# Cached-page attention with two sets of logit banks, the next step's logits issued before the present step's values, and page numbers read ahead of the waits

## What was changed

The step loops of all engines are unrolled. Logits get two sets of banks (0 to 2 and 3 to 5), transposed weights use banks 6 and 7, and the value products and their transposes reuse the step's logit banks. Query blocks and new keys get a second buffer; the page buffers stay as they are. TensorE now runs logits(g+1) before values(g) for g of 1 and 2, and each load queue issues keys(g+1) before values(g). ScalarE prepares queries two steps ahead, and VectorE starts the scores of the next step before it takes out the present step's result. The page loaders, here and in two functions of the second layer, read all numbers of a set into registers before they wait for the buffer and issue.

```diff
         def load_pages(eng, pages, g, s, to, src, sig, used=None):
 
+            numbers = []
             for p in range(NPG):
...
-                page = eng.value_load(cell, min_val=0, max_val=NPOOL - 1)
-                if p == 0 and used is not None:
-                    eng.wait_ge(*used)
+                numbers.append(eng.value_load(cell, min_val=0, max_val=NPOOL - 1))
+            if used is not None:
+                eng.wait_ge(*used)
+            for p, page in enumerate(numbers):
...
+                def z(g):
+                    b = 3 * (g % 2)
+                    return PS[:, b:b + 3, :].rearrange("p a n -> p (a n)")[:, 0:W]
...
+                    def keys(g):
+                        load_pages(eng, pages, g, s, K, io["sb_kT"], keys_in, (logit_ready.sem, logit_ready.at(g)))
+
+                    def values(g):
+                        load_pages(eng, pages, g, s, VV, io["sb_v"], values_in, (out_ready.sem, out_ready.at(g)) if g else None)
+                        new_values(g)
                     eng.wait_ge(stored.sem, stored.at(0))
-                    load_pages(eng, pages, 0, s, VV, io["sb_v"], values_in)
-                    new_values(0)
-                    with eng.Fori(1, STEPS) as g:
-                        load_pages(eng, pages, g, s, K, io["sb_kT"], keys_in, (logit_ready.sem, logit_ready.at(0) + g))
-                        load_pages(eng, pages, g, s, VV, io["sb_v"], values_in, (out_ready.sem, out_ready.at(0) + g))
-                        new_values(g)
+                    values(0)
+                    keys(1)
+                    for g in range(1, STEPS):
+                        if g + 1 < STEPS:
+                            keys(g + 1)
+                        values(g)
...
+                    logits(0)
+                    values(0)
+                    logits(1)
+                    for g in range(1, STEPS):
+                        if g + 1 < STEPS:
+                            logits(g + 1)
+                        values(g)
...
+                    queries(0)
+                    queries(1)
+                    for g in range(STEPS):
+                        softplus(g)
+                        if g + 2 < STEPS:
+                            queries(g + 2)
+                        weights(g)
...
+                    scores(0)
+                    for g in range(STEPS):
+                        exponents(g)
+                        turns(g)
+                        if g and g + 1 < STEPS:
+                            scores(g + 1)
+                        outs(g)
+                        if g == 0:
+                            scores(1)
```

More of the change, by code:

```diff
@@ L1242, in stick_sample @@
                 soft = free[:, 0:2 * W].rearrange("p (i n) -> p i n", i=2)
-                QB = free[:, 2 * W:2 * W + 256].rearrange("p (s a r) -> p s a r", s=2, a=4)
+                QBs = [q.rearrange("p (s a r) -> p s a r", s=2, a=4) for q in
+                       (free[:, 2 * W:2 * W + 256], gated_rows[:].rearrange("p i m n -> p (i m n)"))]
                 pT = OT[:, 4:8, :].rearrange("p k n -> p (k n)")[:, 0:(NPG + 1) * P]\
                     .rearrange("p (k r) -> p k r", r=P)
-                KN = OT[:, 4:8, :].rearrange("p k n -> p (k n)")[:, (NPG + 1) * P:(NPG + 1) * P + 8 * LS]\
-                    .rearrange("p (a k) -> p a k", a=4)
+                KNs = [OT[:, 4:8, :].rearrange("p k n -> p (k n)")[:, (NPG + 1) * P + 8 * LS * i:(NPG + 1) * P + 8 * LS * (i + 1)]
+                       .rearrange("p (a k) -> p a k", a=4) for i in range(2)]
                 of_query = pT[0:LS, 0, :]
                 earlier = pT[0:LS, 1, 0:LS]
-                BUILT = 5
-                z = PS[:, 0:3, :].rearrange("p a n -> p (a n)")[:, 0:W]
+                BUILT = 6
+                def z(g):
+                    b = 3 * (g % 2)
+                    return PS[:, b:b + 3, :].rearrange("p a n -> p (a n)")[:, 0:W]
                 block = stage.enter_context(nc.Block(no_gpsimd_drain=True))
@@ L1278, in _ @@
                     step = Chain(pool, pool_step)
-                    step(pool.memset(QB, 0.0))
+                    for q in QBs:
+                        step(pool.memset(q, 0.0))
                     step(pool.memset(of_query, 0.0))
@@ L1295, in _, with logits @@
                     nc.tensor.matmul(PS[:, 7, 0:LS], of_query, earlier, start=True, stop=True).then_inc(summed.sem, 1)
-                    with pe.Fori(0, STEPS) as g:
+                    def logits(g):
+                        QB, KN, b = QBs[g % 2], KNs[g % 2], 3 * (g % 2)
                         for s in (page_in[0], value_in[0]):
                             pe.wait_ge(s.sem, s.at(LOADED) + g * LOADED)
-                        pe.wait_ge(seq_ready.sem, seq_ready.at(1) + g)
+                        pe.wait_ge(seq_ready.sem, seq_ready.at(g + 1))
+                        if g >= 2:
+                            pe.wait_ge(out_read.sem, out_read.at(2 * g - 2))
                         for c in range(2):
@@ L1303, in _ @@
                                 for a in range(4):
-                                    nc.tensor.matmul(PS[32 * a:32 * a + 32, c, :], QB[:, s, a, :],
+                                    nc.tensor.matmul(PS[32 * a:32 * a + 32, b + c, :], QB[:, s, a, :],
                                                      K[s][:, 4 * c:4 * c + 4, a, :], start=(s == 0), stop=(s == 1))
@@ L1307, in _ @@
                             for a in range(4):
-                                mm = nc.tensor.matmul(PS[32 * a:32 * a + 32, 2, 0:LS], QB[:, s, a, :],
+                                mm = nc.tensor.matmul(PS[32 * a:32 * a + 32, b + 2, 0:LS], QB[:, s, a, :],
                                                       KN[:, a, LS * s:LS * s + LS],
@@ L1311, in _, with values @@
                         mm.then_inc(logit_ready.sem, 1)
-                        pe.wait_ge(weight_ready.sem, weight_ready.at(1) + g)
+                    def values(g):
+                        b = 3 * (g % 2)
+                        pe.wait_ge(weight_ready.sem, weight_ready.at(g + 1))
                         for n in range(2):
                             for p in range(4 * n, 4 * n + 4):
-                                mm = nc.tensor.transpose(PS[:, 3 + n, (p % 4) * P:(p % 4 + 1) * P],
+                                mm = nc.tensor.transpose(PS[:, 6 + n, (p % 4) * P:(p % 4 + 1) * P],
                                                          soft[:, 1, p * P:(p + 1) * P], ident[:])
                             mm.then_inc(turned.sem, 1)
-                        nc.tensor.transpose(PS[0:LS, 5, 0:P], soft[:, 1, PAST:W], ident[:]).then_inc(turned.sem, 1)
+                        nc.tensor.transpose(PS[0:LS, b + 2, 0:P], soft[:, 1, PAST:W], ident[:]).then_inc(turned.sem, 1)
                         for s in (page_in[1], value_in[1]):
                             pe.wait_ge(s.sem, s.at(LOADED_V) + g * LOADED_V)
-                        pe.wait_ge(turned_read.sem, turned_read.at(2) + 2 * g)
-                        pe.wait_ge(scaled.sem, scaled.at(2) + 2 * g)
+                        pe.wait_ge(turned_read.sem, turned_read.at(2 * g + 2))
+                        pe.wait_ge(scaled.sem, scaled.at(2 * g + 2))
                         for s in range(2):
@@ L1328, in _ @@
                                     v = VV[s][:, p, a * P:(a + 1) * P] if p < NPG else VN[s][:, a * P:(a + 1) * P]
-                                    mm = nc.tensor.matmul(PS[32 * a:32 * a + 32, 6, s * P:(s + 1) * P], w, v,
+                                    mm = nc.tensor.matmul(PS[32 * a:32 * a + 32, b, s * P:(s + 1) * P], w, v,
                                                           start=(p == 0), stop=(p == NPG))
                         mm.then_inc(out_ready.sem, 1)
-                        pe.wait_ge(keep_ready.sem, keep_ready.at(1) + g)
+                        pe.wait_ge(keep_ready.sem, keep_ready.at(g + 1))
                         for s in range(2):
-                            mm = nc.tensor.transpose(PS[:, 7, s * P:(s + 1) * P], out_rows[:, s, :], ident[:])
+                            mm = nc.tensor.transpose(PS[:, b + 1, s * P:(s + 1) * P], out_rows[:, s, :], ident[:])
                         mm.then_inc(tail_ready.sem, 1)
+                    logits(0)
[5 more added lines that the diff above has]
+                        values(g)
                 @block.scalar
@@ L1339, in _, with queries @@
                     step = Chain(act, act_step)
[L1340 to L1344, removed]
+                    def queries(g):
+                        QB, KN, at = QBs[g % 2], KNs[g % 2], 2 * LS * g + NPR
+                        if g >= 2:
+                            act.wait_ge(logit_ready.sem, logit_ready.at(g - 1))
+                        nc.scalar.activation(KN, KTT[:, :, at:at + 2 * LS], ACT.Copy)
                         for s in range(2):
@@ L1349, in _ @@
                                 last = nc.scalar.activation(QB[rows, s, :, c:c + LS],
```

(70 more changed lines are left out.)

## The computation

```python
def sb_mixer(q, k, v, q_base):
    ...
        z = jnp.einsum('bqhd,bkhd->bhqk', qi, k).astype(jnp.float32) * (dh ** -0.5)
        before = k_pos[None, :] < q_pos[:, None]
        log_keep = jnp.where(before, jax.nn.log_sigmoid(-z), 0.0)
        after = lax.cumsum(log_keep, axis=3, reverse=True) - log_keep
        w = jnp.where(before, jnp.exp(jax.nn.log_sigmoid(z) + after), 0.0)
        return jnp.einsum('bhqk,bkhd->bqhd', w.astype(v.dtype), v)
```

## The kernel as it stood

| | |
|---|---|
| Median time of three runs | 1882.5 us |
| Profiled execution: its own time / its span | 1891.73 us / 1890.1 us |
| TensorE busy over the span | 1681.6 us, 89% |
| VectorE / ScalarE busy | 804.9 us / 653.7 us |
| Bytes moved | 353.15 MB, 187 GB/s on average |
| Mean granted TensorE clock | 0.924 |

### Profiler output for the unedited kernel

How to read it: one execution, slowest core, us unless ns; L and a number is a source line. 1 busy time by engine, 2 the same in 40 slices (tenths; PEclk the granted TensorE clock), 3 DMA queues, 4 the chain that set the end, 5 groups by cost and what they waited for, 6 DMA issues and landing times. The chain is left out here.

```text
span 1890.1 us, 33624 instructions
## 1 busy us (share of the span) xinstructions
PE 1681.6 (89%) x13768; PEld 1507.7 (80%) x13768; DVE 804.9 (43%) x1046; ACT 653.7 (35%) x938; POOL 117.0 (6%) x242
## 2 busy tenths in 40 slices
PE   4999999975558999999999999979976677999999
PEld 3999999962345799999999999958753344699999
DVE  2434445232224444434544435234456554344434
ACT  3333334332211233333433334353355232233332
POOL 0000000012310000000000000032100122000000
PEclk9999999996775999999999999969978787999999
DMA  9596446358942554344763446064373564444330
GB/s 388 201 288 261 155 157 269 134 222 297 333 187 78 199 203 170 134 152 172 301 266 136 146 167 239 1 220 140 90 274 163 168 200 132 172 185 169 144 134 29
DMA packets 72420, 353.15 MB, mean 187 GB/s; under 512 B 11567, under 2 KB 36927, under 8 KB 56416
## 3 DMA queue, kind: packets, MB, share of 16 engines
q1 hardware_dynamic: 60880, 316.91, 45.4%
q0 software_dynamic: 11264, 33.76, 5.4%
q10 hardware_dynamic: 144, 0.59, 0.1%
HBM read 344.60 MB, written 18.03 MB: 192 GB/s over the span
## 5 line engine op out<-in xcount | busy, mean ns | idle before, releaser
L458 DVE TENSOR_TENSOR sb_Wlow<-sb_ring,sb_Whigh 128x2048 fp32r<-128x2048 f32 x158 | 362.0, 2292 | 412.4 <-ACT sb_Whigh L455 412.4
L455 ACT ACTIVATE sb_Whigh<-sb_ring 128x2048 fp32r<-128x2048 f32 x158 | 301.6, 1910 | 308.9 <-PE PS L546 183.5
L546 PE MATMUL PS<-sb_Hhigh,sb_Whigh 128*128 128x320 f32 x1344 | 226.0, 310 | 0.7 <-DVE sb_Wlow L458 0.7
L546 PE MATMUL PS<-sb_Hhigh,sb_Wlow 128*128 128x320 f32 x1344 | 224.4, 309 | 0.0
L546 PE MATMUL PS<-sb_Hlow,sb_Whigh 128*128 128x320 f32 x1344 | 224.4, 309 | 0.0
L546 PEld LDWEIGHTS PS<-sb_Hhigh,sb_Whigh 128*128 128x128 f32 x1344 | 203.6, 188 | 3.2 <-issue 2.2
L546 PEld LDWEIGHTS PS<-sb_Hlow,sb_Whigh 128*128 128x128 f32 x1344 | 204.2, 188 | 0.0
L546 PEld LDWEIGHTS PS<-sb_Hhigh,sb_Wlow 128*128 128x128 f32 x1344 | 204.1, 188 | 0.0
L650 ACT ACTIVATE sb_H<-PS 128x320 f32<-128x320 f32 x88 | 38.5, 437 | 411.2 <-PE PS L546 396.9
L693 DVE TENSOR_TENSOR sb_H<-sb_H,PS 128x320 f32<-128x320 f32 x88 | 42.9, 488 | 246.0 <-ACT sb_H L650 246.0
L546 PE MATMUL PS<-sb_Ghigh,sb_Whigh 128*128 128x320 f32 x704 | 119.1, 309 | 0.0
(11 more groups left out here) (424 smaller groups left out, 2085.9 us busy)
## 6 DMA issues: line engine op xcount, KB each, us to landing
sb_ring<-w_slots SPq DMA_DIRECT2D x119, 2048.0 KB, 8.6
sb_s_K<-sb_kT SPq DMA_DIRECT2D x32, 256.0 KB, 6.2
sb_s_K<-sb_kT POOLq DMA_DIRECT2D x32, 256.0 KB, 5.7
sb_s_V<-sb_v SPq DMA_DIRECT2D x32, 256.0 KB
sb_s_V<-sb_v POOLq DMA_DIRECT2D x32, 256.0 KB, 5.7
sb_KS<-slc_kT SPq DMA_DIRECT2D x64, 128.0 KB, 2.2
sb_C<-cmp_k POOLq DMA_DIRECT2D x32, 128.0 KB, 2.8
sb_C<-cmp_k SPq DMA_DIRECT2D x32, 128.0 KB, 2.6
```

Of the source, the lines that this page charges most:

```text
L455: nc.scalar.activation(Ws[0][:, b], columns, ACT.Copy).then_inc(high_done.sem, 1)
L458: nc.vector.tensor_tensor(Ws[1][:, b], columns, Ws[0][:, b], ALU.subtract).then_inc(low_done.sem, 1)
L546: mm = nc.tensor.matmul(to, Ws[w][:, b, q % KT, i, :], ins[x][:, q, :], start=(first and (w, x) == PASSES[0] and q == tiles[0]), stop=(las ...
```

## On the chip

About level: a run takes 0.41% more time than it did.

The changed kernel takes 1890.53 us (median of 20 runs) against 1883.37 us for the kernel before (20 runs): a ratio of 1.0041, 95% interval 1.0026 to 1.0057, so about 7 us slower. (Ratios here are estimated from the single runs and differ a little from the quotient of the medians.) The profiled executions don't show that sum: 1888.6 us of span after, 1890.1 us before. Single runs of the changed kernel lie between 1878 and 1903 us. So the stage that was changed is compared by its own stretch, from the first logits to the end of the last copy out of PSUM (the memory that TensorE writes its results to, and whose banks hold the logits).

The account below looks back on a forecast made before the run. It took page transfers, and when they may start, to bound the cached-page stage: holes of about 7 and 8 us and late values(0) move its end from 541 to near 549 us, giving 1891 us, range 1880 to 1899.

Parts of the forecast that it names:

- main reason: Cached-page stage: with single K and VV buffers, when transfers may start counts; keys(2) ahead of values(1) wait for logits(1).
- The holes: Cached-page stage: transfers stop about 7 us after keys(1) land, and about 8 us before values(3) start.
- The 2 us that it allowed: Both holes: about 2 us for transfers to start again after the products, logits(1) or those of step 2, end.
- The early page numbers: Start of the cached-page stage: values(0) about 5 us later, two or three surviving to keys(1); later waits win back a few at most.
- The size of the stage's loss: End of the cached-page stage: near 549 us instead of 541, with values(3) landing near 542.
- It expected nothing elsewhere: Other stages whose loaders also read page numbers early: no effect expected.
- The strongest counter-case: Cached-page stage: smaller transfer holes, the engine chain binds, and hiding logits and softplus takes 6 us off, for 1876 us.

## Looking back

### Why the prediction was right, and where it wasn't

The prediction said 1891 us, 8.5 above the time that it started from; 1890.53 us were measured, 7.2 above the kernel before. Its main reason holds, two of its sizes do not, and these two errors largely cancel: that the number is met within 1 us is luck. Below, keys(g) and values(g) are the page transfers of step g (of 0 to 3), and logits(g) are TensorE's first products of that step, which read keys(g).

**The cause.** The kernel became slower because the new order makes the transfers of the cached pages stop, and this stage lives on them: before, the DMA engines were 97% busy from 441 to 488 us and 96% from 493 to 530, with one pause of 3 us between (the 93 to 98% of the prediction leave out the stretch with that pause). Keys and values have one buffer each, so transfers can only start when the products that read the buffer are done. The change issues keys(2), which must wait for logits(1), ahead of values(1) on the same queue; values(1) went out at 484.6 us instead of 465.1, and from 468 to 476 us the DMA share was 0.04. At the end values(3) went out alone at 530.4 instead of 515.7, after a pause of 9 us with a share of 0.01. The stage grew from 99.75 to 110.55 us. With the order of before put back on queues, TensorE and VectorE, and all the rest of the change kept, it took 100.9 us and the kernel 0.9994 of the time before (0.9971 to 1.0017). With half the pages loaded in steps 1 to 3 the stage of the changed kernel was 12.0 us shorter than that of the kernel before (85.5 against 97.5 us), with all of them it is 10.8 us longer: the overlap itself works, and the transfers turn it into a loss.

**The holes.** The prediction put the first at about 7 us and the last at about 8. They measured 8 and 9 us. It placed the landing of keys(1) at 469.5, the start of keys(2) at 476.5, the landing of values(2) at 523 and of values(3) at 542 us; in the trace logits(1) start at 470.0 when keys(1) are there, and the other three come at 476, 521 and 544. The 2 us that it allowed for the transfers to start again behind the products stand in none of its rows; here the DMA share was 0.46 already from 476 to 477 us, behind logits that end at 475.4.

**The early page numbers.** The prediction held that reading them first delays values(0) by 5 us, of which two or three reach the second step. With them alone in the kernel before, values(0) were issued 3.8 us later and the second logits came 2.2 us later; the stage was 1.2 us longer, less than two profiles of one kernel differ, and the time the same (1.0005, 0.9985 to 1.0025).

**The size of the stage's loss.** The prediction expected the stage to end 8 us later, at 549; it ended at 553 us, 10.8 us longer from its first logits and starting 0.9 us later. Half of the missing 4 us is the end of the last transfers: the pause ahead of values(3) was 9 us and not 8, and their set took 13 us (531 to 544) and not 12. The other half is what follows that landing: about 1 us until the products start, then 8 us (545.15 to 553.06) of products, copies and tail, together 9 where 7 were reckoned.

**What the prediction left out.** It expected nothing elsewhere. In two profiles of each kernel the linear attention behind the stage took 66.5 and 62.0 us before the change and 59.6 and 55.1 after it, 6.9 us less on average, and in its second half TensorE had a granted clock of 0.59 and 0.58 before and 0.71 and 0.86 after. Two kernels with the order of before and all pages took 62.3 and 62.4 us. With half the pages, though, it was the other way round: 55.3 us in the kernel before and 64.7 in the changed one. So it isn't shown that the change itself makes the stage behind shorter. By the profiles, 10.8 and 11.6 us lost less 6.9 leave 4 to 5 us; the medians say 7. How much of the loss the stage behind returns on average stays open.

**The strongest counter-case** was that smaller holes would let the hidden softplus take 6 us off. The run with half the pages comes near that case, and its stage gains twice as much, 12 us, though logits(2) still wait 10.0 us for keys(2) there.

### What to carry to other kernels

Before work is overlapped, ask which buffers the transfers go into. Two sets of logit banks bought an overlap of engines, but the page buffers, which the 95% busy DMA engines fill, stayed single, and an earlier read of one buffer became a later refill of the other. The Trainium skill, "Trainium Kernel Development and Optimization", section "Best Practices", advises double buffers so that transfers and computing overlap; here what was doubled was not what the transfers needed. Where a queue issues several streams in order, put first the one whose buffer comes free first: here a wait at the head, for logits(1), held back values whose buffer was free 9 us earlier. Neither a second page buffer nor the swapped order of the queues alone was run, so what they would give is not shown.

### What the runs showed of the hardware

Linear attention is the same code in all eight profiles, yet took 55.1 to 66.5 us. Windows of its second half, in the kernel before and in the kernel before with half the bytes (the third number from the end is the granted clock):

```profile
571.00:608.00 37.00, 30.81 (x263) 21.77 (x255) 21.04 (x37) 4.48 (x6) 0.00 (x0) 0.59 0.09 28
```

```profile
567.00:592.00 25.00, 19.12 (x238) 14.34 (x236) 19.21 (x33) 4.47 (x6) 0.00 (x0) 0.93 0.11 31
```

The granted clock was 0.59 and 0.93 of 2.4 GHz on average. In the first it stood at 0.50 (1.2 GHz) from 571 to 600 us, in the second at 1.00 (2.4 GHz) from 574 to 592 us; the same 24 products of queries and states took 418 ns each in the first and 272 ns in the second. The two stretches differ by 12 us, more than the change itself cost. What set the clock was not tried.

The DMA engines moved 372 GB/s over 45 us in the changed kernel, and 385 GB/s in the 25 us from 495, against 350 GB/s there before and 353 with the early reads alone. The Trainium skill, "Perfetto Trace Analysis", section "Roofline", gives 358 GB/s as a core's share of HBM and says that a core alone can exceed it, up to about 435 GB/s; the trace lies between the two.
